# Moving one expert-selection step by one block, and redistributing the row products around it

**Profiler page.** The page is one execution under the profiler, slowest core; times in us unless marked ns, Lnnn a source line. Parts: engine busy times, 40 slices in busy tenths (PEclk is TensorE's granted clock), DMA queues, the critical chain, the costliest instruction groups (busy, mean ns, idle before and its releaser), DMA issues. The chain is left out here.

```text
span 3236.4 us, 50718 instructions
## 1 busy us (share of the span) xinstructions
PE 3127.4 (97%) x17340; PEld 2853.4 (88%) x17340; DVE 2660.7 (82%) x4832; ACT 998.2 (31%) x1462; POOL 1119.7 (35%) x848
## 2 busy tenths in 40 slices
PE   7999998998899999999999999799999999999998
PEld 7999977998899999999999999688888888888877
DVE  5444543898999999999999996799999999999954
ACT  5545532111222223333333333222222222222242
POOL 1111110111354555554545452333333343333300
PEclk9999998999999999999999999899999999999999
DMA  4211142112499999999999997999999999999911
GB/s 120 62 49 56 47 146 79 38 44 58 149 317 289 281 288 289 306 351 329 348 330 348 329 346 279 350 377 342 366 340 365 341 364 344 364 342 363 334 47 59
DMA packets 405748, 807.25 MB, mean 249 GB/s; under 512 B 36192, under 2 KB 260080, under 8 KB 398192
## 3 DMA queue, kind: packets, MB, share of 16 engines
q0 software_dynamic: 110592, 402.70, 35.8%
q1 hardware_dynamic: 273136, 302.08, 28.4%
q10 hardware_dynamic: 21888, 100.67, 7.9%
HBM read 690.84 MB, written 114.50 MB: 249 GB/s over the span
## 5 line engine op out<-in xcount | busy, mean ns | idle before, releaser
L1516 POOL DMA_INDIRECT h<-in_peer_u,ga_rows x384 | 576.2, 1500 | 535.9 <-DVE ea_acc L2000 451.4
L158 PE MATMUL re_banks<-x_rest_hi,ea_uhi 128*128 128x384 f32 x2048 | 701.1, 342 | 38.4 <-POOL ea_ulo L1697 13.8
L160 PE MATMUL re_banks<-x_rest_hi,ea_ulo 128*128 128x384 f32 x2048 | 700.3, 342 | 0.0
L159 PE MATMUL re_banks<-x_rest_lo,ea_uhi 128*128 128x384 f32 x2048 | 693.2, 338 | 0.0
L1516 POOL DMA_INDIRECT eo_ring<-in_peer_v,ga_rows x384 | 409.1, 1065 | 686.3 <-DVE h L2319 624.3
L2319 DVE SCALAR_TENSOR_TENSOR h<-eo_ring,eo_share,h 128x1024 f32<-128x1024 f32 x384 | 490.5, 1278 | 0.0
L2000 DVE CUSTOM_DVE_ANT_0 h<-h,x_plain 128x1024 f32<-128x1024 f32 x384 | 453.3, 1217 | 6.1 <-DMA h<-in_peer_u,ga_rows 6.0
L158 PEld LDWEIGHTS re_banks<-x_rest_hi,ea_uhi 128*128 128x128 f32 x2048 | 388.7, 190 | 45.8 <-issue 37.7
L159 PEld LDWEIGHTS re_banks<-x_rest_lo,ea_uhi 128*128 128x128 f32 x2048 | 389.2, 190 | 0.0
L160 PEld LDWEIGHTS re_banks<-x_rest_hi,ea_ulo 128*128 128x128 f32 x2048 | 387.1, 189 | 0.0
L2244 ACT ACTIVATE eo_phi<-eo_prod 128x512 fp32r<-128x512 f32 x192 | 121.7, 634 | 789.5 <-DVE eo_prod L2293 712.5
(11 more groups left out here) (362 smaller groups left out, 5719.3 us busy)
## 6 DMA issues: line engine op xcount, KB each, us to landing
ea_raw<-in_peer_u SPq DMA_DIRECT2D x512, 128.0 KB, 6.7
x_region<-in_peer_v SPq DMA_DIRECT2D x128, 512.0 KB, 8.6
act_scratch<-ea_stage ACTq DMA_DIRECT2D x128, 384.0 KB, 7.3
w_scratch<-x_region ACTq DMA_DIRECT2D x24, 2048.0 KB, 10.4
x_region<-w_scratch SPq DMA_DIRECT2D x16, 1536.0 KB, 10.8
x_region<-act_scratch SPq DMA_DIRECT2D x16, 1536.0 KB, 14.9
eo_wt<-w_scratch SPq DMA_DIRECT2D x16, 1536.0 KB, 11.1
eo_at<-act_scratch SPq DMA_DIRECT2D x16, 1536.0 KB, 15.1
```

Of the source, the lines that this page charges most:

```text
L158: nc.tensor.matmul(out, w[0], x[0], start=first, stop=False)
L159: nc.tensor.matmul(out, w[0], x[1], start=False, stop=False)
L160: return nc.tensor.matmul(out, w[1], x[0], start=False, stop=last)
L1516: nc.gpsimd.indirect_dma_start(out=dst, out_offset=None, in_=table, in_offset=bass.IndirectOffsetOnAxis(ap=self.rows[:, m % GT, m // GT:m ...
```

**Starting point.**

| what | before |
|---|---|
| median of 3 runs | 3237.52 us (3236.75 to 3238.39) |
| the profiled execution: time, span | 3238.14 us, 3236.4 us |
| TensorE busy | 3127.4 us, 97% |
| TensorE weight load busy | 2853.4 us, 88% |
| VectorE busy | 2660.7 us, 82% |
| ScalarE busy | 998.2 us, 31% |
| GpSimd busy | 1119.7 us, 35% |
| HBM traffic over the span | 249 GB/s |
| idle before VectorE's dots (L2000), most of it until a DMA lands | 6.1 us |

**Reference program.**

```
s = einsum('thpc,hpnc->thpn', q, keys)          # 8 heads, 2 x 128 subkeys
sv, si = top_k(s, 16)
cand = sv[:, :, 0, :, None] + sv[:, :, 1, None, :]   # sums of pairs
cs, ci = top_k(cand, 16); eidx = take_along_axis(cidx, ci)
g = softmax(cs)
u = U[eidx]                                      # U: 16384 x 1024
act = gelu(einsum('thkd,td->thk', u, x))
out = einsum('thk,thkd->td', g * act, V[eidx])
```

**Patch.**

`best_sums` of the first dense tile is called in step 7 instead of step 6, and the dots of steps 7 to 11 are counted anew. Steps 0 to 5 have none, step 6 keeps two, and the sum over all steps stays 24.

```
 RING = 6
-DOTS_FIRST = (0, 0, 0, 0, 0, 0, 2, 4, 4, 4, 5, 5)
+DOTS_FIRST = (0, 0, 0, 0, 0, 0, 2, 2, 5, 5, 5, 5)
...
                 elif j < 2 * GT:
                     subkey(first, 1)
                     keep_chosen(first, i)
-                elif j == 2 * GT:
+                elif j == 2 * GT + 1:
                     best_sums(first, GT)
                 for m in range(sum(DOTS_FIRST[:j]), sum(DOTS_FIRST[:j + 1])):
                     dot(m, m % RING, m // RING, ga.dots[:, m:m + 1])
```

**Effect.** Run time stayed within half a per cent, up by 0.24%.

| what | before | after |
|---|---|---|
| median of 15 runs | 3237.09 us (3236.01 to 3240.37) | 3245.17 us (3241.20 to 3246.52) |
| ratio of after to before | | 1.0024, 95% interval 1.0017 to 1.0031 |
| the profiled execution's span | 3236.4 us | 3244.0 us |
| TensorE busy | 3127.4 us | 3127.0 us |
| VectorE busy | 2660.7 us | 2660.6 us |

The kernel became 8.1 us slower. No engine has more work; what grew is the idle time before the dots.

A forecast was written before the change was run, and what follows sets the result against it. The prediction took TensorE to be bound by VectorE at the change. Of 3 to 5 us gained at the ninth block about 1 us would remain; 3237.5 less about 0.7 gave 3236.8 us, range 3233.5 to 3239.8.

The forecast's parts named there:

- TensorE is bound by VectorE, and waits 6.8 us in one piece: At the change, TensorE waits 6.8 us in one piece for VectorE's low part of the ninth block, started at 877.99 us.
- the tenth block's low part would then stand behind them: Step 7: the tenth low part follows the moved sums, ending near 887 to 889 us, 12.4 us after the ninth.
- cutting TensorE's wait in two: Ninth and tenth blocks: the earlier ninth start is followed by a wait at the tenth; about 1 us of gain remains.
- Step 6 shrinks to 4.7 us; the first rows land at 871 to 874 us, so the ninth block starts 3 to 5 us earlier: Step 6 keeps turn, two dots and low part, 4.7 us if rows are there; ninth block starts 3 to 5 us earlier.
- Four steps of five dots follow, 33 us without waits; VectorE leaves step 11 at 920 to 922 us: After the moved sums: four five-dot steps take 33 us without waits; VectorE leaves step 11 at 920 to 922, not 923.
- A hole of 2 us in the ring's supply gives the gain back: During the sums the ring refills two dots later, with DMA full; a 2 us hole there cancels the gain.
- the way to the other side that the prediction named: Gathers starve 3 to 4 us during the sums, TensorE waits at blocks eleven to fourteen: about 3240 us.
- The loops behind shift with VectorE's arrival: Loops after these steps: they move in time with VectorE's arrival; no separate size given.

**Why the prediction was wrong.**

The main cause: with the sums moved away, VectorE reached the first two dots before their rows had landed and stood 7.1 us (3.63 and 3.48 us) waiting for DMA. Before, the 7.7 us of sums covered this landing and the first dots waited 0 us. The sums then still had to be done one step later, with the ring of buffers full, so that GpSimd issued no fetch for 9.8 us and the later dots waited 7.0 us instead of 5.4. The stretch that VectorE needs for the ninth to the fourteenth block of U (steps 6 to 11) grew by these 7.1 and 1.6 us, from 56.2 to 64.9 us, and the time rose from 3237.1 to 3245.2 us.

What shows it:

- The move of the sums alone, with the old counts of dots, took 3243.7 us; the new counts alone 3236.8 us, beside 3237.6 us of the kernel before. The counts are not the cause.
- The sums in step 7 but no dot ahead of them, in step 6, took 3239.5 us (ratio 1.0007, not told from 1): with no wait at the first dots, most of the loss went, though the sums stayed beside the tenth block. GpSimd's longest wait for a free buffer fell with it, to 5.4 us.
- Two dots kept ahead of the sums, and the sums cut into pieces between later dots so that the ring never stood still over 2.2 us at a time, left the kernel 5.5 us slower (2.6 to 8.4), with 6.1 us of waits at the first two dots. GpSimd's waits for a free buffer still summed to 17.7 us, where the kernel before had 11.2.
- The sums left in step 6, but no dot before step 9, took 3250.1 us without any wait at the first dots: the ring stood full for 18.3 us, later dots waited 9.2 us instead of 5.4, and VectorE waited 8.4 us for high parts. So a wait at the first dots is not the only way to lose time here.

Point by point:

- "TensorE is bound by VectorE, and waits 6.8 us in one piece" was right. So was that the moved sums are no less work, and that the tenth block's low part would then stand behind them. But cutting TensorE's wait in two was to leave about 1 us of gain, and 6.76 us became 6.38 and 2.42 us, 8.80 us in all.
- "Step 6 shrinks to 4.7 us; the first rows land at 871 to 874 us, so the ninth block starts 3 to 5 us earlier" is the step that failed first. In the kernel after, counted from the ninth turn and put on the time axis of the kernel before, the rows of the first dot were in at 871.7 us and those of the second at 876.4 us. The first gather took 4.7 us from the start of its issue to its dot, the second 8.0 us; the DMA share was 0.40 at 865 to 869 us and 1.01 in the 8 us behind. That no dot waited at 875.70 us before bounded only the first landing; the second could be as late as 876.84 us. The ninth low part came 0.4 us earlier instead of 3 to 5. The Trainium skill (DMA: Bandwidth & Descriptors, section Anatomy of one DMA — SWDGE (gpsimd) path) gives a DMA of this path about 2.0 us plus its bytes at 436 GB/s, which by estimate makes 3.2 us for the 512 KB of one gather; the rows here say 4.7 us for the first and 8.0 us for the second, and the measurement decides.
- "Four steps of five dots follow, 33 us without waits; VectorE leaves step 11 at 920 to 922 us" is the second step that failed. The work was sized rightly, but the waits for rows were put at nothing without a reason, though the dots of the kernel before waited 5.4 us, in good part with the DMA engines full (a share of 1.04 at 900 to 910 us). Those four steps took 40.2 us, 33.2 of work and 7.0 of waits, and began 5.2 us later than step 8 did before (counted from the ninth turn). On the same time axis VectorE left step 11 at 931.8 us instead of 923.0.
- "A hole of 2 us in the ring's supply gives the gain back" named the right second cost and sized it too small. So did the way to the other side that the prediction named, 3 to 4 us of starving gathers and 3240 us; slower by over 0.2% had a chance of 0.02, and 0.24% was measured. GpSimd waited 9.8 us for a free buffer, and the DMA share fell to 0.05 for 4 us. Later dots waited 7.0 us instead of 5.4 us, 1.6 us of the 8.7. How the 8.1 us split between the exposed wait and the full ring isn't shown. The kernel with the sums in pieces lost 5.5 us, plus or minus 2.9, with the exposed wait and without the long standstill; but its shorter waits for free buffers are in these 5.5 us.
- "The loops behind shift with VectorE's arrival" was right: the 8.7 us stood at 8.8 us some 70 us later and at 8.1 us in the medians.

Why TensorE's waits grew by only 5.5 us (9.4 to 14.9) when 8.7 us were lost: the second gap brought a second stretch at a lower granted clock, 0.75 at 889 to 893 us with 12 matmuls where 3.06 us at full clock hold 18, and 0.82 in the next 4 us with 20 instead of 25. That is some 2 us more. The kernel before had one such stretch there, behind its one gap. From the ninth turn to the first copy of kept dots, TensorE's busy time rose by 2.3 us (116.8 to 119.2 us, 645 matmuls in both) and its idle time by 6.4 us (9.1 to 15.5 us), together the 8.7 us.

**What to carry to other kernels.**

Work that stands between the issue of a chain's first transfers and their first use can hide their landing, as 7.7 us of sums did here: before moving it away, look for the first use's wait, which is 0 as long as it is hidden, and bound every landing the step needs, not the first alone. Where one engine both drains a ring and does long other work, the order "wait for the transfers, then work with the ring full" can make engine and DMA stand still in turn, as it did here, and the sum of an engine's instructions doesn't show it. Splitting a wait of TensorE in two is no gain if the work behind it is the same. And waits that the old trace shows further on (5.4 us here) belong in the sum of a forecast too.

**What the hardware showed that was not expected.**

The second gather of a burst landed 4.7 us behind the first though it was issued 1.4 us behind it; over the 34 gathers between 864 and 945 us the profile counts 5.0 to 12.4 us from issue to landing, 8.9 in the median. TensorE's granted clock was 0.53 of full speed, near its lower level (1.2 of 2.4 GHz), in the 4 us behind an idle of 6.4 us, and 0.75 and 0.82 in the 8 us from 889 us, about an idle of 2.4 us. The length of the idle alone didn't decide it: in the same execution an idle of 2.3 us that ended at 930.2 us was followed by 1.00 over 4 us, and with the sums in pieces one of 1.8 us by 0.57 at 899 to 903 us. With the dots of steps 6 to 8 put off, the eleventh block's high part, for which VectorE did not wait in the kernel before, held it for 7.3 us.
